# A mixture-of-experts trunk: how the last two experts' rows get back to their tokens

**Trace summary.** One profiled execution on the slowest core, in us unless ns is written; L12 is line 12 of the kernel. 1 busy time (PEld: TensorE's weight loads), 2 busy tenths in 40 slices (PEclk: granted clock), 3 DMA queues, 4 the chain that ended last, 5 costly groups with the idle time before them and its releaser, 6 DMA issues.

```text
span 732.6 us, 9914 instructions
## 1 busy us (share of the span) xinstructions
PE 702.8 (96%) x3541; PEld 580.8 (79%) x3541; DVE 518.7 (71%) x558; ACT 401.7 (55%) x410; POOL 110.2 (15%) x119
## 2 busy tenths in 40 slices
PE   5999999999999999999999989999999999999955
PEld 4897988888788888888888758888888888888832
DVE  4688777898425071532734779999999999999937
ACT  6626765666422131232413347777777777777723
POOL 4300000000000000000000130333333333331110
PEclk9999999999999999999999999999999999999997
DMA  9652330000333233223591489999999999999527
GB/s 330 163 150 58 115 110 6 29 16 1 102 115 109 66 97 129 86 87 115 222 371 68 146 300 393 396 390 367 369 373 373 369 386 355 371 382 369 234 95 278
DMA packets 85889, 155.47 MB, mean 212 GB/s; under 512 B 6309, under 2 KB 37151, under 8 KB 85860
## 3 DMA queue, kind: packets, MB, share of 16 engines
q1 hardware_dynamic: 79696, 141.57, 54.4%
q0 software_dynamic: 6112, 13.49, 5.0%
q10 hardware_dynamic: 52, 0.01, 0.0%
HBM read 150.64 MB, written 12.58 MB: 223 GB/s over the span
## 4 chain that ended last, share of the span: by engine, by line
PE 89%; DVE 4%; DMA 3%; ACT 2%; issue 1%; SPq 0%; ACTq 0%; DVEq 0%; POOLq 0%
PE ps L500 25%; PE ps L502 25%; PE ps L501 25%; PE ps L1566 2%; DMA y_in<-y_rows 1%; PE ps L1685 1%; PE ps L1623 1%; PE ps L1492 1%; PE ps L1592 1%; DMA y_rows<-ye,y_col 1%; PE ps L1520 1%; PE ps L1350 1%; DVE soft L1876 1%; PE ps L1312 1%; PE ps L1314 1%
## 5 line engine op out<-in xcount | busy, mean ns | idle before, releaser
L468 DVE TENSOR_TENSOR ring_lo<-raw_a,ring_hi 128x2048 fp32r<-128x2048 f32 (+2 forms) x58 | 115.5, 1995 | 95.8 <-ACT ring_hi L462 95.8
L468 DVE TENSOR_TENSOR ring_lo<-raw,ring_hi 128x2048 fp32r<-128x2048 f32 x71 | 161.4, 2290 | 12.3 <-ACT ring_hi L462 11.0
L462 ACT ACTIVATE ring_hi<-raw 128x2048 fp32r<-128x2048 f32 x71 | 136.2, 1920 | 19.6 <-PE ps L502 19.6
L462 ACT ACTIVATE ring_hi<-raw_a 128x2048 fp32r<-128x2048 f32 (+2 forms) x58 | 97.4, 1680 | 32.4 <-PE ps L502 32.2
L500 PE MATMUL ps<-hT_hi,ring_hi 128*128 128x512 f32 x288 | 113.4, 394 | 1.6 <-DVE hT_lo L1732 1.0
L502 PE MATMUL ps<-hT_hi,ring_lo 128*128 128x512 f32 x288 | 112.2, 390 | 0.0
L501 PE MATMUL ps<-hT_lo,ring_hi 128*128 128x512 f32 x288 | 112.2, 389 | 0.0
L500 PE MATMUL ps<-ring_hi,xT_hi 128*128 128x512 f32 x240 | 94.8, 395 | 1.7 <-DVE xT_lo L2114 1.7
L502 PE MATMUL ps<-ring_hi,xT_lo 128*128 128x512 f32 x240 | 93.8, 391 | 0.0
L501 PE MATMUL ps<-ring_lo,xT_hi 128*128 128x512 f32 x240 | 93.6, 390 | 0.0
L500 PEld LDWEIGHTS ps<-hT_hi,ring_hi 128*128 128x128 f32 x288 | 54.1, 188 | 13.1 <-issue 1.2
(11 more groups left out here) (356 smaller groups left out, 1216.7 us busy)
## 6 DMA issues: line engine op xcount, KB each, us to landing
raw<-in_w_down SPq DMA_DIRECT2D x25, 1024.0 KB
raw<-in_w_gate SPq DMA_DIRECT2D x47, 512.0 KB
raw<-in_w_up SPq DMA_DIRECT2D x47, 512.0 KB
raw_a<-in_w_in SPq DMA_DIRECT2D x15, 1024.0 KB
raw_a<-in_w_gate SPq DMA_DIRECT2D x17, 512.0 KB
raw_a<-in_w_up SPq DMA_DIRECT2D x17, 512.0 KB
raw_a<-in_w_down SPq DMA_DIRECT2D x7, 1024.0 KB
raw_a<-in_w_in SPq DMA_DIRECT2D x10, 512.0 KB, 7.5
```

What stands on the lines that cost most here:

```text
L462: act.activation(ring_hi[:, c[0] % SPLIT, 0:width], buf[:, 0:width], ACT.Copy).then_inc(hi_ready, 1)
L468: dve.tensor_tensor(ring_lo[:, s, 0:width], buf[:, 0:width], ring_hi[:, s, 0:width].bitcast(F32), ALU.subtract).then_inc(lo_ready, 1)
```

**Starting point.**

| what | before |
| --- | --- |
| median of 3 runs | 736.55 us |
| the profiled execution, its span | 734.32 us, 732.6 us |
| TensorE busy (PE) | 702.8 us, 96% |
| VectorE busy (DVE) | 518.7 us, 71% |
| ScalarE busy (ACT) | 401.7 us, 55% |
| GpSimd busy (POOL) | 110.2 us, 15% |
| HBM written | 12.58 MB |
| share of the chain that ended last: PE, DVE, DMA | 89%, 4%, 3% |

**Task.**

```python
def hierarchical_moe(h, w_group, b_group, w_router, b_router, w_gate, w_up, w_down):
    ...
    top_v, top_i = lax.top_k(el_sel, TOP_K)
    wts = jax.nn.softmax(top_v, axis=-1) * g_prob[:, None]
    e_idx = g_idx[:, None] * EXPERTS_PER_GROUP + top_i
    gate = jnp.sum(jax.nn.one_hot(e_idx, N_EXPERTS, dtype=jnp.float32) * wts[..., None], axis=1)
    out = jnp.zeros_like(t)
    for e in range(N_EXPERTS):
        a = jax.nn.silu(t @ w_gate[e]) * (t @ w_up[e])
        out = out + gate[:, e:e + 1] * (a @ w_down[e])
    return out.reshape(B, S, D)
...
        x = x + hierarchical_moe(h, w_group[l], b_group[l], w_router[l], b_router[l],
                                 w_gate[l], w_up[l], w_down[l])
    return rmsnorm(x, norm_final)
```

**Patch.** y_rows is filled with zeros early in the kernel. The weight of each slot of each tile is found by small matmuls before the loop over the experts, and the experts' rows are scaled by it as they leave PSUM. The rows of the first fourteen experts go to DRAM as before and are read back once these stores are done; VectorE adds two blocks of tokens to x2 and GpSimd the other two. The rows of the last two experts stay on the chip: they are split into high and low parts, multiplied by one-hot matrices that put each row on its token, summed in PSUM, and added to x2 by VectorE. GpSimd computes the last inverse roots.

```diff
-    SUM_PE, SUM_DVE = (1, 2), (0, 3)
-    LAST_ORDER = (0, 3, 1, 2)
...
+    LAST = 2
+    BACK_ORDER = (2, 0, 3, 1)
...
+    SUM_BANK = ((2, 3), (0, 1), (5, 6), (7, 4))
+    END_BANK = (7, 4)
...
+            for b in range(2):
+                sp.wait_ge(y_out[b], 16 * (NE // 2 - 1))
+                sp.sem_inc(sp_free, 1)
+            sp.wait_ge(lo_ready, split_count(K(C_OVER - 9)))
+            for t in BACK_ORDER:
+                for r in range(2):
+                    sp.dma_start(y_in[2 * t + r], rows_of(t, r)).then_inc(y_back[t], 16)
...
-            for b in range(2):
-                sp.wait_ge(y_out[b], NE // 2 * 16)
-            for t in LAST_ORDER:
-                for r in range(2):
-                    sp.dma_start(y_in[:, t, r, :], rows_of(t, r)).then_inc(y_back[t][r], 16)
...
+            pool.wait_ge(lo_ready, C_PAIR[0] + 1)
+            pool.wait_ge(zero_set, 1)
+            for c in range(2 * TB):
+                pool.dma_start(y_rows[c * P:(c + 1) * P, :], zero_rows[:, :]).then_inc(y_zero, 16)
...
+            w_all = wts[:, :, :].rearrange("p r t -> p (r t)")
+            pool.wait_ge(wts_ready, 1)
+            pool.tensor_copy(w_parts[:, :, 0], w_all).then_inc(w_split, 1)
+            pool.wait_ge(w_split, 1)
+            pool.tensor_tensor(w_rest[:, :], w_all, w_parts[:, :, 0], ALU.subtract).then_inc(w_split, 1)
+            pool.wait_ge(w_split, 2)
+            pool.tensor_copy(w_parts[:, :, 1], w_rest[:, :]).then_inc(w_split, 1)
+            pool.wait_ge(w_split, 3)
+            pool.tensor_tensor(w_parts[:, :, 2], w_rest[:, :], w_parts[:, :, 1], ALU.subtract).then_inc(w_split, 1)
+            pool.wait_ge(w_split, 4)
+            pool.tensor_tensor(at_w[:, :, :, :],
+                               at_tile[:, :, :].unsqueeze(2).broadcast_to([P, 2 * TB, 3, SLOT_TILES]),
+                               w_parts[:, :, :].unsqueeze(3).broadcast_to([P, 2 * TB, 3, SLOT_TILES]),
+                               ALU.mult).then_inc(at_w_ready, 1)
+            pool.wait_ge(y_zero, 16 * 2 * TB)
...
-            for tile in range(NE - 3, NE):
-                y_store(tile, tile % 2, (tile + 1) // 2)
+            y_store(NE - 3, 1, NE // 2 - 1)
+            for i, t in enumerate((2, 3)):
+                pool.wait_ge(y_back[t], 32)
+                for r in range(2):
+                    if r == 1:
+                        pool.wait_ge(y_add_p, 2 * i + 1)
+                    pool.tensor_tensor(x2[:, t, :], x2[:, t, :], y_in[2 * t + r], ALU.add).then_inc(y_add_p, 1)
...
+                pool.wait_ge(ss_ready, MB + 2 * TB + t + 1)
+                pool.tensor_scalar(ms[:, 12 + t:13 + t], ss[:, 12 + t:13 + t], 1.0 / D, EPS, ALU.mult, ALU.add).then_inc(ms_end, 1)
+                pool.wait_ge(ms_end, t + 1)
+                pool.tensor_tensor(rstd[:, 12 + t:13 + t], ms[:, 12 + t:13 + t], neg_half[:, 0:1], ALU.pow).then_inc(rstd_end, 1)
...
-            def y_half(c, b, free, yb=5):
+            def y_half(c, b, tile):
                 after(act, c)
-                act.wait_ge(ye_free, free)
-                act.activation(ye[b][:, 0:512], bank(yb), ACT.Copy).then_inc(y_a, 1)
+                act.wait_ge(ye_free, tile + 1)
+                act.activation(ye[b][:, 0:512], bank(5), ACT.Copy, scale=w_slot[:, bass.ds(tile, 1)]).then_inc(y_a, 1)
+
+            def yl_high(c, b, tile, yb=(5, 6)):
+
+                after(act, c)
+                for half in range(2):
+                    act.activation(yl_hi[b][:, 512 * half:512 * half + 512], bank(yb[half]), ACT.Copy,
+                                   scale=w_slot[:, bass.ds(tile, 1)]).then_inc(yl_h, 1)
...
+            for b in range(2):
+                act.wait_ge(y_out[b], 16 * (NE // 2 - 1))
+            yl_high(K(C_OVER - 3), 0, NE - 2)
+            yl_high(K(C_OVER - 1), 1, NE - 1, END_BANK)
...
+                act.wait_ge(sum_done, t + 1)
+                act.wait_ge(ss_ready, MB + 2 * TB + t)
+                act.activation(junk3[:, :], x2[:, t, :], ACT.Square, accum_out=ss[:, 12 + t:13 + t]).then_inc(ss_ready, 1)
...
+            pe.wait_ge(at_w_ready, 1)
+            for c in range(2 * TB):
+                ins = pe.matmul(bank(7)[:, 0:3 * SLOT_TILES], at_part[:, c, :],
+                                at_w[:, c, :, :].rearrange("p k t -> p (k t)"), start=c == 0, stop=c == 2 * TB - 1)
+            ins.then_inc(w_ps, 1)
...
+            def placed(b, t, start, stop):
+
+                for half in range(2):
+                    part = slice(512 * half, 512 * half + 512)
+                    pe.matmul(bank(SUM_BANK[t][half]), place_l[b][:, t, :], yl_hi[b][:, part], start=start, stop=False,
+                              skip_group_check=True)
+                    ins = pe.matmul(bank(SUM_BANK[t][half]), place_l[b][:, t, :], yl_lo[b][:, part], start=False,
+                                    stop=stop, skip_group_check=True)
+                return ins
+
+            pe.wait_ge(place_set, 2 * TB)
+            pe.wait_ge(yl_l, 2)
+            placed(0, 0, True, False)
+            placed(0, 1, True, False)
+            pe.wait_ge(yl_l, 4)
+            placed(1, 0, False, True).then_inc(sum_ps, 1)
+            placed(1, 1, False, True).then_inc(sum_ps, 1)
+            for t in range(2, TB):
+                placed(0, t, True, False)
+                placed(1, t, False, True).then_inc(sum_ps, 1)
...
-                dve.tensor_copy(ye[b][:, 512:1024], bank(yb + 1)).then_inc(y_v, 1)
+                dve.wait_ge(ye_free, tile + 1)
+                dve.tensor_scalar(ye[b][:, 512:1024], bank(6), w_slot[:, bass.ds(tile, 1)], None, ALU.mult).then_inc(y_v, 1)
+
+            def place_tile(b, tile, n):
+
+                dve.tensor_copy(tok[b][:, 0:1], x_row[:, bass.ds(tile, 1)]).then_inc(tok_set, 1)
+                dve.wait_ge(tok_set, 2 * n + 1)
+                for t in range(1, TB):
+                    ins = dve.tensor_scalar(tok[b][:, t:t + 1], tok[b][:, 0:1], float(-P * t), None, ALU.add)
+                ins.then_inc(tok_set, 1)
+                dve.wait_ge(tok_set, 2 * n + 2)
+                for t in range(TB):
+                    dve.tensor_scalar(place_l[b][:, t, :], slot_no_f[:, :], tok[b][:, t:t + 1], None,
+                                      ALU.is_equal).then_inc(place_set, 1)
+
+            def yl_low(b, n, tile, yb=(5, 6)):
+
+                for half in range(2):
+                    part = slice(512 * half, 512 * half + 512)
+                    dve.wait_ge(yl_h, n + half)
+                    dve.scalar_tensor_tensor(yl_lo[b][:, part], bank(yb[half]), w_slot[:, bass.ds(tile, 1)],
+                                             yl_hi[b][:, part].bitcast(F32), ALU.mult, ALU.subtract).then_inc(yl_l, 1)
+
+            def add_placed(t, n):
+                dve.wait_ge(sum_ps, n)
+                if t < TB - 1:
+                    ins = dve.tensor_tensor(x2[:, t, :], bank(SUM_BANK[t][0], 2), x2[:, t, :], ALU.add)
+                else:
+                    for half in range(2):
+                        part = slice(512 * half, 512 * half + 512)
+                        ins = dve.tensor_tensor(x2[:, t, part], bank(SUM_BANK[t][half]), x2[:, t, part], ALU.add)
+                ins.then_inc(sum_done, 1)
...
+            dve.wait_ge(w_ps, 1)
+            link(dve.tensor_reduce(w_slot[:, :], bank(7)[:, 0:3 * SLOT_TILES].rearrange("p (k t) -> p t k", k=3),
+                                   AX_X, ALU.add))
+            dve.sem_inc(w_ready, 1)
...
                         if step == NE - 4:
                             xe_lo(NE)
-            y_half(K(C_OVER - 3), 0, NE - 1)
-            y_half(K(C_OVER - 1), 1, NE, 0)
+                        else:
+                            place_tile(0, NE - 2, 0)
+                            place_tile(1, NE - 1, 1)
+            def add_back(t, n):
+                dve.wait_ge(y_back[t], 32)
+                for r in range(2):
+                    if r == 1:
+                        dve.wait_ge(y_add_d, n + 1)
+                    dve.tensor_tensor(x2[:, t, :], x2[:, t, :], y_in[2 * t + r], ALU.add).then_inc(y_add_d, 1)
+
+            yl_low(0, 1, NE - 2)
+            add_back(0, 0)
+            yl_low(1, 3, NE - 1, END_BANK)
+            add_back(1, 2)
+            dve.wait_ge(gfin_in, 16)
+            for t in range(TB):
+                if t < 2:
+                    dve.wait_ge(y_add_d, 2 * t + 2)
+                else:
+                    dve.wait_ge(y_add_p, 2 * t - 2)
+                add_placed(t, t + 1)
...
-            for i, t in enumerate(SUM_PE):
-                for r in range(2):
-                    ins = dve.tensor_scalar(w_diag[:, i, r, :], ident[:, :], wts[:, r, t:t + 1], None, ALU.mult)
...
+            for t in range(TB):
+                dve.wait_ge(rstd_end, t + 1)
+                halves = 2 if t == TB - 1 else 1
                 for half in range(halves):
                     part = slice(half * D // halves, (half + 1) * D // halves)
```

(149 more changed lines are left out.)

**Forecast.** TensorE bounds until the last expert, then a chain of small waits; last product near 706.7 us, VectorE until about 723, last write 2.7: 725.8 against 732.6, about 7 us less. Expected 729.5 us, between 726.0 and 734.0.

**Effect.** New time over old: 0.9953, so close to no change.

The changed kernel takes 732.76 us, the median of 8 runs (730.9 to 734.22); the kernel before, run beside it, 735.91 us, the median of 8 (734.49 to 740.35). The ratio is 0.9953, with a 95% interval from 0.9931 to 0.9975: faster by 0.47%, 3.2 us by the medians, less than half of the 7 us forecast.

A forecast was written before the change was run, and what follows sets the result against it.

The forecast's parts named there:

- The chain of stores, read back and sums: Behind the last product: two late stores of 3.3 and 3.2 us, 8.1 us read-back wait and 7.2 us TensorE sums are removed.
- The zero rows: Early in the kernel: written before 76 us, while the DMA queues are half idle, and should cost nothing.
- The one-hot tiles: In VectorE's stream ahead of the split at 694.73 us: some 3 us of building, moving TensorE's last product about 2.5 us.
- The slot weights: Before the last expert: the weights per slot cost TensorE some 0.6 us.
- VectorE alone sets the end: After the last product near 706.7 us: VectorE's 128x1024 operations of 1.28 us run until about 723 us.
- GpSimd's two adds per block: In the tail after the last product: they fit under VectorE's operations, adding no time.
- the strongest way to the other side: GpSimd's adds and VectorE's last splits slow each other, and evictions make TensorE wait: about 742 us; slower by over 0.5%: 0.05.
- late evictions in every expert: Part of the 742 us case: scaled evictions take VectorE's small slack in every expert, so TensorE waits each time.
- The placing products: In the tail: TensorE's sixteen placing matmuls for the last tile, 0.23 us apart, fit under VectorE's operations.
- The inverse roots on GpSimd: In the tail: GpSimd's inverse roots fit under VectorE's operations, adding no time.

**Why the prediction had the direction right and the size twice too large.**

The main cause of the small gain: GpSimd's four adds run beside VectorE's last split and its adds, and the two engines hold each other up, each operation ending about its own undisturbed length after one of the other engine's. With these four adds left out, and the rest as it was, so that the rows read back for two of the four blocks are missing from the output, the kernel takes 727.06 us instead of 732.76; the kernel before takes 735.9 in one set of runs and 735.1 in the other. So the early read back and the sums by one-hot products would be worth 8 to 9 us if the four adds cost nothing, and the adds took 5 to 6 us of it back. The forecast was 729.5 us, about 7 us less than before, with a range of 726 to 734. That the range holds the result is owed to its width, as the largest single loss stood in the sum at nothing. The forecast gave 0.82 to a gain of over 0.5% and 0.13 to a change within 0.5%; the measured 0.47% is of the second kind, though its interval (0.25 to 0.69%) spans the border.

- *The chain of stores, read back and sums goes.* Right. Before, two stores of 3.3 and 3.2 us, an 8.1 us wait for the read back and 7.2 us of sums on TensorE stood one behind the other; after, none of them is on the chain. The zero rows, written from 45.8 us on and landed by 62 us, added no wait to TensorE's. Scaling the rows on their way out of PSUM took VectorE 0.75 us instead of 0.68, and TensorE had no new wait for it.
- *The one-hot tiles delay TensorE's last product by about 2.5 us.* Nearly: building them took 2.55 us (696.61 to 699.16 us) and the product came 3.1 us later than before, counted from the last expert's transposes, as the split behind them was slowed too; with GpSimd's adds left out it came 2.0 us later. With the tiles built behind the last split the product came 3.1 us earlier again, but the kernel took 734.73 us, 2 us more: the building then ran beside GpSimd's adds, and its eight 128x128 steps took 9.3 us instead of 1.8; what the delay costs by itself stays open.
- *The slot weights cost TensorE 0.6 us.* They cost 0.8: 0.43 us of products, and a hold-up behind them while ScalarE waited 2.8 us for the weights.
- *VectorE alone sets the end, with operations of 1.28 us, until about 723 us.* This step failed. VectorE lost 5.4 us to GpSimd's adds, and behind them the chain that ended last went over TensorE's placing products from 713.9 to 722.4 us. With GpSimd's adds left out VectorE ends at 722.5 us, near the forecast; with them at 729.2, in a trace that was 1.0 us late already at the last transposes.
- *GpSimd's two adds per block fit under VectorE's work.* This is the term that was mis-sized: put at nothing, it was 5 to 6 us. The prediction had it only as the strongest way to the other side, where together with late evictions in every expert it was to end at 742 us. In the trace VectorE's last split took 3.88 instead of 2.29 us, one block's two adds 5.42 instead of 2.48, the other's 3.31: 5.4 us in all, where the four adds themselves take VectorE 4.9 us. Moved to VectorE, at 1.22 us each, they cost the kernel 5.1 us over the run without them, and it takes 732.13 us: the same, within the intervals, as with GpSimd doing half of the eight.
- *The placing products, sixteen at 0.23 us, fit as well.* 24 of them stood behind the second low part (the low part of the last expert's rows, written by VectorE), eight of the other expert's among them, and twelve of these took 0.43 us each on the chain, as TensorE had been idle for 3.2 us and its granted clock was down to 0.50. VectorE waited 1.3 + 0.6 us for the sums. With filler products in the gap the clock stayed at 1.00 and these waits went, but the scalings then waited 1.2 us for the inverse roots instead of 0.4, and the kernel took 731.79 us, not clearly less. The idle time itself came from the low part, which stood behind the slowed adds: with GpSimd's adds left out TensorE waited 0.4 us there.
- *The inverse roots on GpSimd fit.* Almost: the last one's two steps took 1.17 and 1.47 us beside VectorE's scalings, where the first one's took 0.19 and 0.57, and the last scaling waited 0.4 us.

The Trainium skill, "SBUF — State Buffer", section "Who interferes with whom" and the page's summary of rules, says that VectorE and GpSimd share one pair of SBUF ports, that of a VectorE instruction with two inputs in SBUF and a GpSimd instruction that reads SBUF the second one waits until the first has finished, and that VectorE's one-input operations can be held up too when they enter a mode that uses both ports. The runs agree: an add of two SBUF tiles went from 1.22 to as much as 3.28 us and ended 1.1 us behind an add of GpSimd's, a 128x128 comparison of one SBUF tile went from 0.28 to as much as 2.39 us (the trace doesn't show in which mode), and the low parts, with one tile in PSUM, stayed at 1.40 us for two. The section "Who interferes with whom" also says that DMA doesn't contend with a compute engine; with GpSimd's adds left out, the split took 2.28 us while the read back landed, which agrees.

The Trainium skill, "GPSIMD Engine Reference", section "Performance versus the Vector engine", has GpSimd's add of two tiles 1.96 times as long as VectorE's. Here it is 2.33 us against 1.22, 1.9 times, where only short steps of VectorE's ran beside it, and 3.2 to 4.3 us beside VectorE's adds.

**What to carry to other kernels.**

An engine that looks idle in the profile is not a free one: before half of an elementwise job goes to GpSimd, see what VectorE does in the same microseconds, and whether its operands lie in SBUF. Where they did here, the two took turns, and VectorE doing all of it was as fast (732.13 us against 732.76). A better place for GpSimd's adds may be where VectorE reads PSUM or waits: VectorE's low parts, which read PSUM, kept their 1.40 us beside the adds, but no run here moves the adds there. And when a chain is shortened, price its new operations as they will run beside the others, not from rows where they ran alone.

**What was not expected of the hardware.**

- Small operations are hit hardest for their length: a one-hot step of 128x128 that takes 0.28 us took up to 2.39 us beside GpSimd's adds, about the length of one of those adds (2.33 us).
- It goes both ways: GpSimd's 128x1 step of an inverse root took 1.17 us in the changed kernel and up to 1.28 us in the variants beside VectorE's 1.28 us scalings, against 0.19 us without.
- A wait of 3.2 us of TensorE was followed by about 6 us at a granted clock of 0.50, though products then came without a gap; with the wait filled, the clock stayed at 1.00.
